# Constant products on TensorE in the waits between stages, and another order for the last differential head

## The diff under test

A new function `occupy` multiplies the constants `ones` into a bank that nobody reads. It is called at every closing, once at the end of the differential attention, and three times near the conformer's end. In the differential stage the weighing of the last head goes ahead of all chunks of `o1`, the norm and split of the head before it move behind the loop on ScalarE and VectorE, and for the first two output chunks ScalarE and VectorE split the next weights ahead of the square, the copy and the sum.

```diff
+            def occupy(bank, n):
+
+                for _ in range(n):
+                    pe.matmul(bank, c_("ones"), const[:, 0:T], start=True, stop=True)
...
                 output(hi, lo, kcs, inside=earlier_squares)
                 sum_square(False, True)
+                occupy(att[:, 0, :], 4)
...
+                occupy(trp[:, :, :].rearrange("p b n -> p (b n)"), 3)
                 taps(DC - 1)
                 channel_sum(DC - 2)
                 channel_sum(DC - 1)
+                occupy(trp[:, :, :].rearrange("p b n -> p (b n)"), 3)
                 pe.wait_ge(c_mu, 1)
...
                 done.then_inc(sum_done, 1)
+                occupy(trp[:, :, :].rearrange("p b n -> p (b n)"), 4)
...
                 banks.take()
-                dense("o1", 0, 3, att_hi, att_lo)
                 pe.wait_ge(d_e, 2 * (last_n - 1))
                 weigh(AH - 1, att[:, 0, :])
-                dense("o1", 3, 2, att_hi, att_lo)
+                dense("o1", 0, 2, att_hi, att_lo)
                 sum_square(True, True)
-                dense("o1", 5, 2, att_hi, att_lo)
+                dense("o1", 2, 5, att_hi, att_lo)
                 dense("o0", 6, 1, att_hi, att_lo)
                 dense("o0", 7, 1, att_hi, att_lo)
                 dense("o1", 7, 1, att_hi, att_lo)
+                occupy(att[:, 1, :], 1)
                 closed(att_hi, att_lo, (8,), DC - 2)
...
# ScalarE, project_out
                 for o in range(first):
-                    one(o, o, False)
+                    s, t = multiplied()
+                    split(s, t)
+                    b, _t = banks.take()
+                    square(lin[b][:, :])
+                    act.activation(hT[:, o, :], lin[b][:, :], ACT.Copy).then_inc(bank_free[b], 1)
# ScalarE, diff
-                    if i == 1 and h:
+                    if i == 1 and 0 < h < AH - 1:
                         out_rms()
-                    if i == 2 and h:
+                    if i == 2 and 0 < h < AH - 1:
                         out_high(h - 1)
...
+                out_rms()
+                out_high(AH - 2)
                 out_square(AH - 1, att[:, 0, :])
# VectorE, project_out
                 for o in range(first):
-                    one(o, False)
+                    split_next()
+                    add_square()
# VectorE, diff
                     if i == 1 and h:
                         b, _t = banks.take()
-                        out_normed(h - 1, lin[b][:, :])
-                        dve.sem_inc(bank_free[b], 1)
-                        if h == AH - 1:
-                            dve.sem_inc(bank_free[1 - b], 1)
+                        if h < AH - 1:
+                            out_normed(h - 1, lin[b][:, :])
+                            dve.sem_inc(bank_free[b], 1)
...
-                    if i == 3 and h:
+                    if i == 3 and 0 < h < AH - 1:
                         out_low(h - 1)
+                out_normed(AH - 2, lin[b][:, :])
+                for bank in (b, 1 - b):
+                    dve.sem_inc(bank_free[bank], 1)
+                out_low(AH - 2)
                 out_normed(AH - 1, att[:, 0, :])
```

## What the kernel has to compute

```python
# first block: x = x + rms_norm(mixer(rms_norm(x))); x = x + rms_norm(conv_ffn(rms_norm(x)))
h = retention(rms_norm(x, a_norm_pre[i]), a_w_in[i], a_w_out[i])
x = x + rms_norm(h, a_norm_post[i])
h = conv_ffn(...);  x = x + rms_norm(h, ffn_norm_post[0])
h = diff_attention(rms_norm(x, b_norm_pre[i]), k_sh, v_sh, b_w_q[i], ...)   # 8 heads
x = x + rms_norm(h, b_norm_post[i])
h = conv_ffn(...);  x = x + rms_norm(h, ffn_norm_post[1])
# second block, its first stage
def conformer_conv(h, w_pw1, b_pw1, w_dw, b_dw, ln_g, ln_b, w_pw2, b_pw2):
    u = h @ w_pw1 + b_pw1
    a, gate = jnp.split(u, 2, axis=-1)
    u = a * jax.nn.sigmoid(gate)
    u = causal_dwconv(u, w_dw, b_dw)          # 31 taps
    u = jax.nn.silu(layernorm(u, ln_g, ln_b))
    return u @ w_pw2 + b_pw2
# then conv_ffn_2, nsa_attention, conv_ffn_2
```

## The kernel as it stood

| | us |
|---|---|
| time, median of 3 runs (lowest, highest) | 2867.98 (2866.2, 2868.55) |
| the profiled execution's own time | 2868.83 |
| its span in the profile | 2867.1 |
| TensorE matmuls busy | 2758.3 (96%) |
| VectorE busy | 1653.4 (58%) |
| ScalarE busy | 1187.5 (41%) |
| GpSimd busy | 152.3 (5%) |

### Its profile

The page is one execution under the profiler, slowest core; times in us unless marked ns, Lnnn a source line. Parts: engine busy times, 40 slices in busy tenths (PEclk is TensorE's granted clock), DMA queues, the critical chain, the costliest instruction groups (busy, mean ns, idle before and its releaser), DMA issues.

```text
span 2867.1 us, 34042 instructions
## 1 busy us (share of the span) xinstructions
PE 2758.3 (96%) x11763; PEld 2088.4 (73%) x11763; DVE 1653.4 (58%) x2297; ACT 1187.5 (41%) x1915; POOL 152.3 (5%) x143
## 2 busy tenths in 40 slices
PE   8999999999999989999999989999998999999999
PEld 6777776888877656888866657888876555788887
DVE  4444436777254755777338965554376777555532
ACT  4333324444244544444336654333234666433321
POOL 0000000000000000000005800000000222000000
PEclk9999999999999999999999999999999999999999
DMA  4222232332322112333231213333333000233332
GB/s 145 74 75 80 74 94 67 95 95 86 93 85 83 57 37 66 95 95 95 87 90 52 59 52 95 90 93 94 91 103 105 16 18 20 75 95 95 95 89 94
DMA packets 419617, 229.31 MB, mean 80 GB/s; under 512 B 7939, under 2 KB 411468, under 8 KB 419404
## 3 DMA queue, kind: packets, MB, share of 16 engines
q1 hardware_dynamic: 418172, 225.18, 26.9%
q10 hardware_dynamic: 1360, 3.02, 0.3%
HBM read 226.07 MB, written 2.10 MB: 80 GB/s over the span
## 4 chain that ended last, share of the span: by engine, by line
PE 83%; DVE 7%; ACT 6%; issue 2%; POOL 2%; DMA 0%; ACTq 0%; DVEq 0%; POOLq 0%
PE lin L763 21%; PE lin L764 21%; PE lin L765 21%; POOL con_p L726 2%; PE lin L1077 1%; PE att L922 1%; PE stat L780 1%; PE att L886 1%; PE att L885 1%; PE att L887 1%; DVE w_both L1985 1%; ACT w_both L1391 1%; PE att L1038 1%; ACT n_pt L1697 1%; ACT log_ms L1406 1%
## 5 line engine op out<-in xcount | busy, mean ns | idle before, releaser
L1985 DVE TENSOR_TENSOR w_both<-raw,w_both 128x1024 fp32r<-128x1024 f32 x427 | 524.1, 1227 | 570.3 <-ACT w_both L1391 555.8
L763 PE MATMUL lin<-xh,w_both 128*128 128x512 f32 x1856 | 742.4, 400 | 7.1 <-DVE w_both L1985 6.8
L764 PE MATMUL lin<-xl,w_both 128*128 128x512 f32 x1856 | 734.5, 396 | 0.0
L765 PE MATMUL lin<-xh,w_both 128*128 128x512 f32 x1856 | 734.2, 396 | 0.0
L1391 ACT ACTIVATE w_both<-raw 128x1024 fp32r<-128x1024 f32 x427 | 452.1, 1059 | 662.4 <-PE lin L765 578.1
L763 PEld LDWEIGHTS lin<-xh,w_both 128*128 128x128 f32 x1856 | 348.7, 188 | 100.9 <-issue 13.0
L764 PEld LDWEIGHTS lin<-xl,w_both 128*128 128x128 f32 x1856 | 348.7, 188 | 86.6 <-issue 3.1
L765 PEld LDWEIGHTS lin<-xh,w_both 128*128 128x128 f32 x1856 | 348.8, 188 | 85.3
L763 PE MATMUL lin<-ffn_hi,w_both 128*128 128x512 f32 x704 | 279.9, 398 | 0.0
L765 PE MATMUL lin<-ffn_hi,w_both 128*128 128x512 f32 x704 | 279.1, 396 | 0.0
L764 PE MATMUL lin<-ffn_lo,w_both 128*128 128x512 f32 x704 | 279.1, 396 | 0.0
(11 more groups left out here) (382 smaller groups left out, 3818.2 us busy)
## 6 DMA issues: line engine op xcount, KB each, us to landing
raw<-in_ffn_w_up SPq DMA_DIRECT2D x176, 512.0 KB, 3.8
raw<-in_ffn_w_down SPq DMA_DIRECT2D x64, 512.0 KB, 4.0
raw<-in_a_w_in SPq DMA_DIRECT2D x48, 512.0 KB, 3.8
raw<-in_ffn_w_down SPq DMA_DIRECT2D x32, 384.0 KB, 3.4
raw<-in_conv_w_pw SPq DMA_DIRECT2D x24, 512.0 KB, 3.9
raw<-in_nsa_w_in SPq DMA_DIRECT2D x21, 512.0 KB, 3.8
raw<-in_a_w_out SPq DMA_DIRECT2D x16, 512.0 KB, 3.8
raw<-in_w_kv SPq DMA_DIRECT2D x16, 512.0 KB, 3.9
```

The source lines that it names most:

```text
L763: pe.matmul(bank, w_hi[s][:, k, :], h, start=start and k == 0, stop=False)
L764: pe.matmul(bank, w_hi[s][:, k, :], l, start=False, stop=False)
L765: done = pe.matmul(bank, w_lo[s][:, k, :], h, start=False, stop=stop and k == kc - 1)
L1985: dve.tensor_tensor(w_lo[s][:, :, :], raw[s][:, :, :], w_hi[s][:, :, :].bitcast(F32), ALU.subtract).then_inc(lo_done[s], 1)
```

## Measured

New time over old: 0.997, so close to no change.

The changed kernel takes 2857.86 us (median of 9 runs, 2853.74 to 2863.2) against 2867.51 us (9 runs, 2865.69 to 2868.59): a ratio of 0.997, 95% interval 0.9961 to 0.9978. The profiled execution took 2856.26 us, 12.6 us less than the profiled one before (2868.83 us).

A forecast was written before the change was run, and what follows sets the result against it. The prediction took TensorE (96% busy) to bound the kernel. Its terms, 2.4 + 1.5 + 0.6 + 2.4 + 1.3 + 4.5, gave 12.7 us, of which 11 us were kept: 2857 us, range 2849 to 2863 us.

The forecast's parts named there:

- terms of 8.2 us (closings and conformer): Time expected back at three closings (2.4, 1.5, 0.6 us) and in the conformer (2.4 and about 1.3 us).
- The end of the differential stage: Last head's weighing first, shorter waits of 2.88 and 2.67 us, and 1.7 us of lower clock: 4.5 us saved.
- The early split: End of the differential stage: splitting the first weight unit before square and copy takes 1.2 us out of the 2.67 us wait.
- the forecast's reserve of 1.7 us: Lower clock behind the 2.67 us wait at the differential stage's end, counted as 1.7 us within the 4.5 us.
- The clock stays up behind four constant products.: At each closing four added matmuls (3.5 us) fill the wait, leave about 1.4 us empty at the first, and prevent half clock.
- The closings' 4.5 us: Saved at full clock: 2.4 us at the first closing, 1.5 us into the differential stage, 0.6 us at the one behind it.
- The conformer's 3.7 us: VectorE's 2.44 us wait for the last taps at half clock, 2.4 us back, plus about 1.3 us behind the norm.
- The 1.3 us forecast for the product behind the norm: Conformer: about 1.3 us saved in the product behind the norm, whose operands come every 1.4 us.
- The other side: Clock falls anyway and added matmuls, twice as long, delay the next chunk at eight places: 2870 us; chance of slower 0.03.

## Afterwards

### Why the total was right and most of its terms were not

The prediction said 2857 us and 12.7 us of single terms, of which 11 us were kept; 2857.86 us was measured, 9.7 us less than before. That the total came so close is luck: terms of 8.2 us (closings and conformer) brought 2.4 us in the profiled pair, and 5.5 us of the 12.6 us between its two executions came from stretches that no term counted.

**The main cause** is the end of the differential stage. From a copy in its middle to the inverse root of its closing, the stage took 105.2 us before and 98.5 us after, 6.8 us of the 12.6 us (a second execution of the changed kernel took 100.7 us). The gain has three parts, each rounded.

- 3.0 us are the new order. With the old order and the constant products the stage took 101.5 us, with the new order 98.5 us, both with the same 3 us or so at half clock (0.97 over 55 us).
- 1.5 us come from one constant product at the stage's end. Behind the wait for the closing's first weights the clock is 0.89 over 15 us in the two traces without that product and 1.00 in all six with it. Set against the kernel before, the old order with the constant products gained 1.5 us behind that product.
- 2.2 us, by the same comparison, come from earlier in the stage, near 1035 and 1049 us, where no constant product stands. In the kernel before the clock fell at both places. In the two executions of the changed kernel it fell at the second alone and at both. So this part is not shown to be the work of the change.

What half clock costs here is seen best in four traces with the new order: 96.7 us at 1.00, 98.5 us at 0.97, 100.7 us at 0.91, and 103.6 us at 0.84. The middle two are the changed kernel, the first leaves out its products in the conformer, the last all its constant products. That is 6.9 us for about 17 us at half speed, 0.4 us for each. Run by itself, the new order without any constant product took 2863.7 us against 2866.3 us, and the constant products in the old order 2862.6 us.

**The end of the differential stage (4.5 us forecast, of which 1.7 us by the clock behind it).** This step held in kind and in size: 3.0 us by the order and 1.5 us by the clock behind the stage's last wait. Without norm and split of the earlier head in the chain, the longest of the last head's waits for the softmax difference fell from 2.88 to 1.26 us, and the weighing starts 1.4 us after the last turn, not 4.8 us. The early split was sized at 1.2 us and measured 0.9 us: the first closing unit waits 1.82 us without it and 0.92 us with it. What failed is the premise that a wait's length tells whether the clock falls. The forecast took waits of 2.67 us and more as those that bring it down. But waits of 1.06, 1.26 and 0.78 us close to each other were followed by half clock here (eight pieces of weighing in 4.06 us), as the forecast's reserve of 1.7 us allowed for, and a wait of 3.25 us elsewhere was not.

**"The clock stays up behind four constant products."** Held for the wait itself: in windows of 12 to 14 us behind all four closings the granted clock is 1.00, TensorE's upper level of 2.4 GHz, while with these products taken out it is 0.72 to 0.76 over the same windows, part of them at 1.2 GHz. Behind the fourth closing the clock fell at the next wait, that of the norm, which has no product in it: the 12 us after it show 0.72 in both kernels. In the conformer the products did not hold it up throughout: 0.88 from 1650 to 1664 us.

**The closings' 4.5 us** (2.4, 1.5 and 0.6 us) were mis-sized. The profiled pair shows 0.8, 0 and 0 us. Taking only these products out of the changed kernel cost 0.7 us over these three closings in its trace, and the new order without any product lost 2.3 us over them. That is 0.03 to 0.11 us for each us at half clock. The step that failed is the worth of half clock: it was sized from the time that TensorE works slowly (read as 7.6 us at the first closing, some 7 us by the clock), less a guess. In the first chunks of the first closing VectorE delivers every 2.05 us and is busy 1.97 of 2 us either way, so TensorE at full clock only waits longer (0.77 and 0.23 us ahead of chunks that had no wait before).

**The conformer's 3.7 us** rested on one execution. In it the clock had fallen ahead of the last taps, 2.4 us on the path, and that time did come back in the profiled pair. But it came back without the products too. The changed kernel without its ten products there ran the same taps at full clock behind a wait of 3.27 us, and so did the new order without any constant product behind 3.25 us; they saved 2.2 and 2.3 us in this stretch, against 1.8 and 2.6 us with the products. So the trace of before showed a place where the clock can fall, not one where it always does. The 1.3 us forecast for the product behind the norm were 0.4 us in the profiled pair, and the variance ahead of it lost 1.0 us to a new fall of the clock. What these ten products bring on average is open: the median without them was 3 to 4 us higher and the mean 2.3 us, with overlapping intervals.

**What no term had:** where the clock falls in code that nobody touched. The sparse attention took 295.5 us before, and 292.2 and 296.5 us in two executions of the very same changed program. So the 3.3 us that the profiled pair saves there can't be credited to the change: executions of one kernel differ by more. The changed kernel's runs spread over 11 us (2853.7 to 2865.2 us), and long runs are those with a low clock: 2853.8 us at 0.997, 2862 to 2863 us at 0.993. The Trainium skill, "TensorE: Matmul & The Clock Gate", section "Part 1: The HAM clock gate", says that the number of slow matmuls at the start of a kernel differs from run to run. Here the same holds in the middle of one: in the 55 us near the end of the differential stage the mean clock was 0.97 in one execution of the changed kernel and 0.91 in the other.

**The other side** of the forecast, 2870 us by doubled products in front of the next chunk, did not come: TensorE was idle 1.36 us between the last product and the first chunk.

In the old order the constant products raised the mean clock over all runs by 0.006, some 35 us less at half speed, and alone they saved 3.7 us: 0.1 us for each. Between runs of the changed kernel, 23 us at half speed (0.997 to 0.993) cost some 9 us, 0.4 us for each. The Trainium skill, "TensorE: Matmul & The Clock Gate", section "Terms", takes the penalty of throttled time as that time times (1 - K/N), one half at half clock. Measured it is near that (0.4) only where TensorE ends the waits; over the first three closings it was 0.03 to 0.11.

### What to carry to other kernels

Constant products in the wait of a closing kept the clock up right behind it in every trace that had them, but price the gain by who ends the next waits: if another engine delivers the chunks, a slow TensorE nearly keeps pace and the clock is worth little. Shortening the chain that TensorE waits for gave 3.0 us at one place; all 27 constant products alone gave 3.7 us for some 35 us less at half speed. A single trace shows where the clock fell once; before a term of a sum is taken from it, compare the same stretch in two executions, untouched code included.

### What was unexpected of the hardware

The same gap does and doesn't bring the clock down: a wait of 3.21 us ahead of the conformer's last taps was followed by half clock in one execution, waits of 3.25 and 3.27 us ahead of the same taps in two others were not. Some 7 us at half clock behind the first closing cost 0.8 us, 0.2 us or nothing as they began at 448, 447 or 446 us. An untouched stage varied by 4.3 us, and the whole program by 11 us, with the mean granted clock between 0.992 and 0.997.
